# Block two's projection of the merged branches, taken from high and low parts that are split on chip

### What does this kernel compute?

```python
def hybrid_layer(x, norm_mix, w_in, w_out_a, w_out_b, w_out_c, w_o, norm_mlp, w_up, w_down, pos):
    proj = rmsnorm(x, norm_mix) @ w_in
    ...                                             # attention in 24 heads
    gates = jax.nn.sigmoid(proj[..., 3 * MIX_WIDTH:]).reshape(B, S, N_BRANCHES, D)
    y_a = flat(o_a) @ w_out_a
    y_b = flat(o_b) @ w_out_b
    y_c = flat(o_c) @ w_out_c
    merged = gates[:, :, 0] * y_a + gates[:, :, 1] * y_b + gates[:, :, 2] * y_c
    x = x + merged @ w_o                            # the product that is changed
    h = rmsnorm(x, norm_mlp)
    return x + jnp.square(jax.nn.relu(h @ w_up)) @ w_down
```

### What was edited?

`wo` takes its product from parts. Its chunks join the sequence that ScalarE rounds and GpSimd splits. `merged` gets a copy in parts, `merged_parts`, with the high and the low part of a k-tile side by side: ScalarE writes the high one and VectorE the low one. Each k-tile's high weights meet both in one product of 512 columns, and its low weights meet the high part in one of 256 columns. VectorE adds the two halves of the bank to `h` one after the other. ScalarE rounds `wo` 0 and 1 right after attention, ahead of the gates, and `wo` 2 and 3 and `up` 0 and 1 between the later steps.

```diff
@@ GpSimd: chunks that it splits
-                for phase in ("z2", "up", "dn"):
+                for phase in ("z2", "wo", "up", "dn"):
@@ TensorE
+            def merged_product(i):
+                q, banks = split_slot("wo", i), (2 * (i % 2), 2 * (i % 2) + 1)
+                for half in range(2):
+                    half_ready("wo", i, half)
+                    for ks in ((0, 1), (2, 3)):
+                        if i == 0:
+                            pe.wait_ge(vector_done, eng.at("merged parts 3" if half and ks[0] else "merged parts 2"))
+                        for c in range(2):
+                            if i >= 2 and half == ks[0] == 0:
+                                pe.wait_ge(vector_done, eng.at(f"h up {2 * i - 4 + c}"))
+                            for k in ks:
+                                kx, kw, ws = 4 * half + k, 4 * half + k, slice(c * P, (c + 1) * P)
+                                mm(bank[:, banks[c]], w_hi[:, q, kw, ws],
+                                   merged_parts[:, kx].rearrange("p a s -> p (a s)"),
+                                   start=kx == 0, stop=False, skip_group_check=True)
+                                last = mm(bank[:, banks[c], 0:S], w_lo[:, q, kw, ws], merged_parts[:, kx, 0],
+                                          start=False, stop=kx == KT - 1, skip_group_check=True)
+                            if half and ks[0] and c == 0:
+                                last.then_inc(tensor_done, eng.step(f"wo {i}"))
+                    last.then_inc(weights_used, eng.step(f"used wo {i}" if half else f"half used wo {i}", weights_used))
...
                 for i in range(4):
-                    plain_product("wo", i, merged, (bank[:, 2 * (i % 2), 0:S], bank[:, 2 * (i % 2) + 1, 0:S]),
-                                  f"wo {i}", ready={} if i else {0: "merged 2", 6: "merged 3"}, free=((vector_done, f"h up {2 * i - 4}"),
-                                                   (vector_done, f"h up {2 * i - 3}")) if i >= 2 else ())
+                    merged_product(i)
@@ ScalarE
                 attention(HEADS_TWO, tile2, turned2, between, after)
+                for i in range(2):
+                    round_chunk("wo", i)
+
+                def merged_hi(i):
+                    act.wait_ge(vector_done, eng.at(f"merged {i}"))
+                    f(merged_parts[:, 2 * i:2 * i + 2, 0], merged[:, 2 * i:2 * i + 2], ACT.Copy) \
+                        .then_inc(scalar_done, eng.step(f"merged hi {i}"))
+
                 functions("sigmoid_and_others")
                 for i in range(4):
                     if i == 2:
                         act.wait_ge(scalar_done, eng.at("z2 out 29"))
                     for br in range(3):
                         g = gates[:, 8 * br + 2 * i:8 * br + 2 * i + 2, :]
                         f(g, g, ACT.Sigmoid).then_inc(scalar_done, eng.step(f"gate {i}" if br == 2 else None))
+                    if 1 <= i <= 2:
+                        merged_hi(i - 1)
                 functions(ln_exp)
+                merged_hi(2)
+                merged_hi(3)
                 for i in range(4):
+                    if i < 2:
+                        round_chunk("wo", i + 2)
+                    if i == 2:
+                        round_chunk("up", 0)
                     if i < 3:
                         take_squares("up", (2 * i, 2 * i + 1))
                     weigh_up((2 * i, 2 * i + 1), 16 + 8 * layer)
-                    if i < 2:
-                        round_chunk("up", i)
+                    if i == 3:
+                        round_chunk("up", 1)
@@ VectorE
+                    dve.wait_ge(scalar_done, eng.at(f"merged hi {i}"))
+                    tt(merged_parts[:, 2 * i:2 * i + 2, 1], dst, merged_parts[:, 2 * i:2 * i + 2, 0], ALU.subtract) \
+                        .then_inc(vector_done, eng.step(f"merged parts {i}"))
...
-                            dve.wait_ge(weights_free[slot_of("wo", i)], eng.freed("wo", i))
-                        tt(h[:, k, :], bank[:, 2 * (i % 2) + c, 0:S], h[:, k, :], ALU.add) \
-                            .then_inc(vector_done, eng.step(f"h up {k}"))
+                            dve.wait_ge(weights_used, eng.at(f"used wo {i}"))
+                        for a in range(2):
+                            tt(h[:, k, :], bank[:, 2 * (i % 2) + c, a * S:(a + 1) * S], h[:, k, :], ALU.add) \
+                                .then_inc(vector_done, eng.step(f"h up {k}" if a else None))
+                            if a == 0:
+                                dve.wait_ge(vector_done, eng.at())
```

More of the change, by code:

```diff
@@ L216 @@
 SPLIT_START, SPLIT_CHUNKS = {}, {}
-for _part, _phases in (("one", ("f1in", "f1out", "z", "f2in", "f2out")), ("two", ("z2", "up", "dn"))):
+for _part, _phases in (("one", ("f1in", "f1out", "z", "f2in", "f2out")), ("two", ("z2", "wo", "up", "dn"))):
     _at = 0
@@ L472, in build @@
         o2 = view(18432, KT, S)
-        merged = view(9216, KT, S)
+        merged, merged_parts = view(9216, KT, S), rounded("merged_parts", 0, KT, 2, S)
         up2 = rounded("up2", 0, 32, 2, S)
```

### What does the profiler show before the change?

One profiled execution on the slowest core, in us unless ns is written; L12 is line 12 of the kernel. 1 busy time (PEld: TensorE's weight loads), 2 busy tenths in 40 slices (PEclk: granted clock), 3 DMA queues, 4 the chain that ended last, 5 costly groups with the idle time before them and its releaser, 6 DMA issues.

```text
span 2008.3 us, 36107 instructions
## 1 busy us (share of the span) xinstructions
PE 1929.0 (96%) x15200; PEld 1859.7 (93%) x15200; DVE 837.2 (42%) x1753; ACT 940.1 (47%) x1467; POOL 1321.1 (66%) x612
## 2 busy tenths in 40 slices
PE   6999997999999999889999999999999999999999
PEld 3999995899999998779999999989999999999999
DVE  3774676372148467735112532233311622233322
ACT  2544454344454445445444445525544445535543
POOL 0878770388878887316887965506896964506896
PEclk8999999999999999899999999999999999999999
DMA  9999650695589886227555643336564643336652
GB/s 325 360 344 312 198 189 22 221 363 170 177 293 367 303 267 187 86 76 262 192 164 168 213 158 112 121 131 189 191 210 148 210 148 113 122 128 189 203 199 98
DMA packets 357074, 398.01 MB, mean 198 GB/s; under 512 B 9016, under 2 KB 319024, under 8 KB 356912
## 3 DMA queue, kind: packets, MB, share of 16 engines
q1 hardware_dynamic: 356752, 395.50, 59.5%
q10 hardware_dynamic: 160, 0.20, 0.0%
HBM read 394.62 MB, written 1.05 MB: 197 GB/s over the span
## 4 chain that ended last, share of the span: by engine, by line
PE 84%; DVE 4%; SPq 3%; ACT 3%; POOL 2%; DMA 1%; issue 1%; ACTq 0%; DVEq 0%
PE bank L719 68%; PE bank L805 6%; PE bank L1131 3%; POOL w_lo L685 2%; PE bank L968 1%; PE bank L934 1%; SPq L580 1%; DVE arena L1730 1%; SPq L547 1%; ACT w_hi L1210 1%; DVE bank L1659 1%; ACT arena L1346 1%; PE bank L750 1%; DVE arena L1774 1%; SPq L590 1%
## 5 line engine op out<-in xcount | busy, mean ns | idle before, releaser
L685 POOL TENSOR_TENSOR w_lo<-ring,w_hi 128x1024 fp32r<-128x1024 f32 (+2 forms) x608 | 1320.9, 2196 | 672.3 <-ACT w_hi L1210 671.7
L719 PE MATMUL bank<-hn,w_hi 128*128 128x256 f32 x2752 | 773.7, 281 | 8.6 <-POOL w_lo L685 8.1
L1210 ACT ACTIVATE w_hi<-ring 128x1024 fp32r<-128x1024 f32 (+2 forms) x608 | 578.3, 976 | 413.1 <-PE bank L719 368.0
L719 PE MATMUL bank<-hn,w_lo 128*128 128x256 f32 x2752 | 766.4, 278 | 0.0
L719 PE MATMUL bank<-hn_lo,w_hi 128*128 128x256 f32 x2752 | 766.3, 278 | 0.0
L719 PEld LDWEIGHTS bank<-hn,w_hi 128*128 128x128 f32 x2752 | 517.9, 188 | 12.4 <-POOL w_lo L685 7.3
L719 PEld LDWEIGHTS bank<-hn_lo,w_hi 128*128 128x128 f32 x2752 | 520.2, 189 | 1.0 <-issue 0.5
L719 PEld LDWEIGHTS bank<-hn,w_lo 128*128 128x128 f32 x2752 | 517.7, 188 | 0.0
L719 PE MATMUL bank<-gated,w_hi 128*128 128x256 f32 x1408 | 248.9, 281 | 0.0
L719 PEld LDWEIGHTS bank<-gated,w_hi 128*128 128x128 f32 x1408 | 216.8, 190 | 0.0
L719 PE MATMUL bank<-gated,w_lo 128*128 128x256 f32 x704 | 198.0, 281 | 0.0
(11 more groups left out here) (214 smaller groups left out, 2206.0 us busy)
## 6 DMA issues: line engine op xcount, KB each, us to landing
ring<-in_ffn_w_in SPq DMA_DIRECT2D x88, 1024.0 KB, 7.2
ring<-in_w_in SPq DMA_DIRECT2D x72, 1024.0 KB, 5.1
arena<-in_ada_w SPq DMA_DIRECT2D x35, 2048.0 KB, 10.5
ring<-in_w_up SPq DMA_DIRECT2D x32, 1024.0 KB, 5.5
ring<-in_w_down SPq DMA_DIRECT2D x32, 1024.0 KB, 5.0
ring<-in_ffn_w_out SPq DMA_DIRECT2D x32, 768.0 KB, 5.5
ring<-in_ffn_w_out SPq DMA_DIRECT2D x32, 640.0 KB, 4.1
ring<-in_w_in SPq DMA_DIRECT2D x16, 512.0 KB, 3.6
```

The costliest lines, as they stand in the source:

```text
L685: pool.tensor_tensor(w_lo[:, q, ks], ring[:, r, k0:k0 + n], w_hi[:, q, ks], ALU.subtract) \
L719: last = mm(out, a, b, start=start and i == 0, stop=stop and i == 2)
L1210: f(w_hi[:, q, half * 4:half * 4 + n], ring[:, r, k0:k0 + n], ACT.Copy).then_inc(weights_rounded, 1)
```

### How long did it take before?

| | before |
|---|---|
| median of 3 executions | 2004.17 us (2003.87 to 2008.47) |
| span of the profiled execution | 2008.3 us |
| mean granted TensorE clock | 0.987 |
| TensorE (PE) busy | 1929.0 us, 96% |
| weight loads (PEld) busy | 1859.7 us, 93% |
| VectorE (DVE) busy | 837.2 us, 42% |
| ScalarE (ACT) busy | 940.1 us, 47% |
| GpSimd (POOL) busy | 1321.1 us, 66% |
| TensorE's share of the chain that ended last | 84% |

### What happened to the run time?

Slower: a run takes 1.1% more time than it did.

| | before | after |
|---|---|---|
| median of 4 executions each | 2004.99 us (2003.87 to 2008.47) | 2027.97 us (2023.5 to 2038.67) |
| ratio, 95% interval | 1 | 1.0112 (1.0085 to 1.0139) |
| span of the profiled execution | 2008.3 us | 2029.2 us |
| mean granted TensorE clock | 0.987 | 0.981 |
| PE busy | 1929.0 us | 1920.8 us |

The change costs 23.0 us by the medians, 1.1%. TensorE is busy for 8 us less and the program is longer all the same: time in which TensorE stands still was added. One line of the waits of the kernel after names it (engine, line and what it waited for: us in total, times, longest).

What follows compares the result with a forecast made beforehand. TensorE was taken as the bound: per layer 13.8 us idle less 6.0 us saved plus 1.5 us for the clock, 9.3 us; 2004.2 + 18.6 = 2022.8 us. Predicted 2022.5 us, 8 times in 10 between 2016 and 2029 us.

Steps and rivals of the forecast that it cites:

- Where TensorE stops, and for how long: Ahead of `y` 2 in each layer: TensorE idles 13.8 us until `merged 0` comes near 1797.8.
- What the product from parts gives back: In `wo`: 0.34 us instead of 0.43 per k-tile and column half, about 21.8 us, 6.0 us less per layer.
- The guess that 512 columns cost twice what 256 do: In `wo`'s products from parts: 256 columns start 0.12 us apart, and 512 columns would take twice that.
- The clock: Behind the stop ahead of `y` 2: half speed for about 3 us, 1.5 us lost per layer.
- What stayed off the path: After `y` 2 starts: the splits of `wo` 2 and 3 and `up` 0 come in time.
- The strongest way to the other side: At the gates: roundings don't delay them beyond `y` 1, TensorE never idles, 12 us saved, 1992 us; faster by over 0.3%: 0.04.

### Why was the prediction right, and which terms were off?

The prediction said 2022.5 us (2016 to 2029); 2027.97 us were measured, 23.0 us above the kernel before where 18.6 were forecast from a slightly lower start.

**Main cause.** The change puts the rounding of the projection's first two weight chunks on ScalarE ahead of the sigmoids of the gates. The branch products `y` come in four groups, each with a weight chunk of its own. The projection's second chunk can only be loaded when the second group has left its ring slot, and the third group needs the PSUM banks that the first merged group frees, which needs the first gates. So TensorE has to stop between the second and the third group until a load has landed that could start only when the second ended. It stopped for 14.05 us in one layer and 15.05 us in the other. Shown from both sides: with the sigmoids put back ahead of the roundings (and of ScalarE's copies of the merged branches), and everything else of the change kept, the kernel took 1995.17 us, 8.6 us less than the kernel before (2003.74 us beside it); with nothing but ScalarE's wait for that chunk put into the kernel before, it took 2033.95 us. With only the first chunk awaited, the stops were 7.3 us each and the time 2014.67 us.

**Where TensorE stops, and for how long.** Forecast 13.8 us per layer, from the load's landing time of 5.1 us, 2 us of rounding, a table load, three sigmoids and five steps of VectorE. Measured 14.05 and 15.05 us. In layer 0 the second chunk landed after 5.1 us, in layer 1 after 6.1 us; that spread is now on the path. Why the changed kernel's four executions lie 15 us apart (2023.5 to 2038.67) and those of the kernel before 5 us is not shown, as only one of the four was profiled. The landing time alone is an unlikely reason: with the same wait put into the kernel before, four executions lie 3.5 us apart. Another possible source is the pace of the long products (below): in the six profiled executions block two's first `y` starts anywhere from 1307.9 to 1316.4 us, with the same code ahead of it.

**What the product from parts gives back.** This is the term that was mis-sized: 6.0 us per layer forecast, 4.8 measured. The prediction named 0.12 us for 256 columns and took 512 as twice that, but then summed with 0.34 us for a pair of products, a high one of 512 columns and a low one of 256. Three times 0.12 is 0.36, and 64 pairs would be 23.0 us and not 21.8, a saving of 4.8 us, the figure that was measured, though made up a little differently; the whole would then have come to about 2025 us. The pairs start 0.353 us apart, and the stage takes 22.6 us. The kernel before shows both paces at full clock: one product of 256 columns every 0.113 us in the long `up` product, but every 0.118 us just ahead of the branch products and in long stretches of block one. Of the 1.2 us too much, 0.8 is this pace in the projection, 0.2 the same pace in the first `up` product behind it (6.95 us instead of 6.75), and 0.2 the old projection, which took 27.6 us on the chain and not 27.8.

The guess that 512 columns cost twice what 256 do holds at the slower pace: with three products of 256 columns in the place of the pair, and the sigmoids first in both kernels, layer 1 took 57.43 us against 57.44. In layer 0 the three products went over to the faster pace, 0.340 us for the three, and the pair did not. What sets the pace is open. The long stop isn't needed for the slower one, nor is a product of 512 columns, and the granted clock is 1.00 at both.

**The clock.** Forecast 1.5 us lost per stop, from a stall of 2.2 us elsewhere in the kernel; measured 1.7 and 2.0 us here. With only the first chunk awaited it was 2.9 us behind a stop of 7.2 us and 2.2 behind one of 7.4, and with the wait alone in the kernel before 2.7 and 3.1 us behind stops of 12.0 us, so the loss doesn't grow with the stop. The granted clock fell to 0.50 while TensorE idled and came back some 3 to 6 us after it resumed. The Trainium skill's page "TensorE: Matmul & The Clock Gate" (section "What's actually happening") states that the throttled state is the default and that activity releases it. The trace agrees: the granted clock was 0.50 at the end of the stop and 1.00 once TensorE had worked again. A row behind one stall gives such a loss only within a factor of about two.

**What stayed off the path.** The prediction held that the splits of the later chunks would come in time. They did: from the start of `y` to the norm's sum TensorE has no wait in either layer of the changed kernel except the one stop. The strongest way to the other side, that the roundings don't hold the gates back and 12 us are saved (1992 us), is not what the change does, but it is near what the kernel with the sigmoids first does: 1995.17 us.

The sum of what was measured: 14.05 + 15.05 us of stops, 3.7 us of half clock, less 9.6 us in the stages behind, is 23.2 us, against 23.0 us by the medians.

### What carries over to other kernels?

Before work that waits for a load is put ahead of other work on an in-order engine, ask which slot the load needs and who frees it: if the engine that frees it depends on what stands behind the wait, that engine stops for the load's whole way, here 14 to 15 us for a change worth 4.8 us per layer. The cure costs nothing but order: the sigmoids first and the roundings behind them turned +23.0 us into -8.6 us, each against its own executions of the kernel before. And a stop of TensorE is paid twice, once for its length and once more, by 1.7 to 3.1 us here, for the clock behind it.

### What did the runs show of the hardware?

In the kernel with the sigmoids put back ahead of the roundings, some of VectorE's steps ran beside GpSimd's split. Those that read both inputs from SBUF took up to 2.6 us instead of 0.69, those with one input from PSUM did not change; GpSimd's pair of steps took 5.12 us instead of 4.65. The timeline of layer 0 of that kernel (line 2062: one input from PSUM; lines 2065 and 2069: both from SBUF):

```profile
1334.85 5.12 POOL L685 TENSOR_TENSOR w_lo<-ring,w_hi 128x1024 fp32r<-128x1024 f32 x2 [1.58 <-ACT w_hi L1231]
1335.18 2.57 DVE L2065 TENSOR_TENSOR arena<-arena 128x512 f32<-128x512 f32 x1
1337.79 0.69 DVE L2062 TENSOR_TENSOR arena<-bank,arena 128x512 f32<-128x512 f32 x1
1338.51 2.00 DVE L2065 TENSOR_TENSOR arena<-arena 128x512 f32<-128x512 f32 x1
```

In the changed kernel, GpSimd's first splits fall almost wholly where VectorE stands still, and all eight low parts of `merged` took 0.69 us. The page "SBUF — State Buffer" of the Trainium skill (section "Who interferes with whom") states that a VectorE instruction with two SBUF inputs contends with a GpSimd instruction that reads SBUF; these rows agree. It cost little: TensorE waited 0.3 us for one of the low parts, and layer 0, where that wait was, took 0.6 us longer than layer 1.

TensorE shows two paces for products of 256 columns from parts at a granted clock of 1.00: one every 0.113 us and one every 0.118 us. They are no matter of the change. The kernel before has both in the same product from parts (line 719), for long stretches at a time. Windows of 40 us, TensorE's products first (x342 and x355), then weight loads, clock, DMA share and GB/s:

```profile
960.00:1000.00 40.00, 40.00 (x342) 40.00 (x341) 1.00 0.54 180
1880.00:1920.00 40.00, 40.00 (x355) 40.00 (x354) 1.00 0.61 199
```

Which pace a stretch has differs between profiled executions with the same code there. From 920 to 980 us the kernel before went at 0.118 us and the changed one at 0.113. `wo` from parts went at the slower pace in seven of the eight layers traced, and so did the first `up` behind it. With three products of 256 columns, layer 0 changed to the faster pace behind a short wait of TensorE; the kernel with the wide product had the same wait and kept the slower pace. In the kernel before with only the wait added, which has no `wo` from parts, the first `up` ran at 0.114 us in layer 0 and at 0.118 us in layer 1. What sets the pace stays open.
